# A weight stream in DRAM: tiles laid out by pairs in place of each partition's whole stream

**Profiler page.** One profiled execution on the slowest core, in us unless ns is written; L12 is line 12 of the kernel. 1 busy time (PEld: TensorE's weight loads), 2 busy tenths in 40 slices (PEclk: granted clock), 3 DMA queues, 4 the chain that ended last, 5 costly groups with the idle time before them and its releaser, 6 DMA issues.

```text
span 489.1 us, 4277 instructions; the slowest of 8 cores (487.0 to 489.1 us)
## 1 busy us (share of the span) xinstructions
PE 404.8 (83%) x1651; PEld 267.9 (55%) x1651; DVE 328.3 (67%) x322; ACT 186.3 (38%) x198; POOL 5.3 (1%) x26
## 2 busy tenths in 40 slices
PE   3884876596869659897799799987899999999992
PEld 3832322242324214685587578765688776776780
DVE  0464267434626551785999888788877798997974
ACT  1500020000000002764657744535666866775201
POOL 4000000000000000000000000000000000000000
PEclk9997988888879798999899999998999999999996
DMA  8999999999999999999999999999999999999963
GB/s 240 322 338 340 343 338 342 328 347 336 339 343 346 331 342 344 338 337 336 338 344 340 336 347 322 343 336 343 345 340 336 344 339 350 332 346 328 327 217 86
DMA packets 13423, 159.80 MB, mean 327 GB/s; under 512 B 1494, under 2 KB 1622, under 8 KB 2780
## 3 DMA queue, kind: packets, MB, share of 16 engines
q1 hardware_dynamic: 12816, 157.03, 94.7%
q10 hardware_dynamic: 588, 2.51, 1.7%
HBM read 158.49 MB, written 1.05 MB: 326 GB/s over the span
## 4 chain that ended last, share of the span: by engine, by line
DMA 54%; PE 23%; DVE 13%; ACT 4%; issue 3%; SPq 1%; DVEq 0%; ACTq 0%
DMA raw<-w_stream 54%; DVE lo L618 5%; PE ps L914 5%; PE ps L865 4%; DVE raw L595 4%; ACT hi L437 4%; PE ps L926 3%; PE ps L860 3%; PE ps L861 3%; PE ps L1090 2%; PE ps L916 1%; SPq L375 1%; DVE arena L672 1%; PE ps L877 1%; PE ps L919 1%
## 5 line engine op out<-in xcount | busy, mean ns | idle before, releaser
L618 DVE TENSOR_TENSOR lo<-raw,hi 128x2048 fp32r<-128x2048 f32 x72 | 163.6, 2287 | 52.5 <-ACT hi L437 52.5
L437 ACT CAST hi<-raw 128x2048 fp32r<-128x2048 f32 x72 | 135.1, 1906 | 100.4 <-DMA raw<-w_stream 99.6
L595 DVE CUSTOM_DVE_ANT_0 raw<-raw,c,columns_sb 128x2048 f32<-128x2048 f32 x47 | 110.3, 2348 | 85.9 <-DMA raw<-w_stream 79.1
L914 PE MATMUL ps<-raw,x_in 128*128 128x512 f32 x128 | 76.8, 756 | 44.6 <-DVE x_in L635 25.9
L860 PE MATMUL ps<-hi,u_own 128*128 128x512 f32 x224 | 92.4, 413 | 12.4 <-ACT hi L437 12.3
L861 PE MATMUL ps<-hi,u_own 128*128 128x512 f32 x224 | 89.1, 398 | 0.0
L914 PEld LDWEIGHTS ps<-raw,x_in 128*128 128x128 f32 x128 | 29.7, 244 | 85.7 <-issue 62.6
L865 PE MATMUL ps<-lo,u_own 128*128 128x512 f32 x224 | 63.6, 406 | 7.0 <-DVE lo L618 6.7
L860 PEld LDWEIGHTS ps<-hi,u_own 128*128 128x128 f32 x224 | 43.0, 192 | 27.3 <-issue 9.7
L458 ACT CAST u_own<-x_in 128x128 fp32r<-128x128 f32 x16 | 4.8, 298 | 129.8 <-DVE x_in L635 129.8
L865 PEld LDWEIGHTS ps<-lo,u_own 128*128 128x128 f32 x224 | 41.3, 191 | 23.1 <-DVE lo L618 15.2
(11 more groups left out here) (127 smaller groups left out, 272.9 us busy)
## 6 DMA issues: line engine op xcount, KB each, us to landing
raw<-w_stream SPq DMA_DIRECT2D x66, 2048.0 KB, 16.3
raw<-w_stream SPq DMA_DIRECT2D x14, 1024.0 KB, 15.1
x_in<-xt ACTq DMA_DIRECT2D x2, 1024.0 KB, 16.8
raw<-w_stream SPq DMA_DIRECT2D x3, 512.0 KB, 7.5
arena<-w_grp SPq DMA_DIRECT2D x1, 1024.0 KB, 17.1
out<-z SPq DMA_DIRECT2D x3, 256.0 KB, 4.2
raw<-w_stream SPq DMA_DIRECT2D x2, 256.0 KB, 6.9
out<-z ACTq DMA_DIRECT2D x1, 256.0 KB, 5.6
```

Of the source, the lines that this page charges most:

```text
L437: nc.scalar.copy(hi[:, m % HI], raw[:, slot(("w", m))]).then_inc(w_hi, 1)
L595: nc.vector.tensor_tensor_reduce(out=tile, in0=tile, in1=c2[:], scale=0.5, scalar=bias[:, n:n + 1], op0=ALU.mult, op1=ALU.add, accum_out=m ...
L618: nc.vector.tensor_tensor(lo[:, s], raw[:, s], hi[:, m % HI].bitcast(F32), ALU.subtract).then_inc(w_lo, 1)
L914: nc.tensor.matmul(ps[:, bank], u_full[:, k, T:], raw[:, s, n * NB:(n + 1) * NB], start=k == 0, stop=k == NK - 1)
```

**Old kernel.**

- time, median of 3 runs: 484.98 us (484.88 to 485.18)
- profiled execution, slowest core: span 489.1 us
- spans of the 8 cores in it: 487.0 to 489.1 us
- TensorE, matmuls: 404.8 us busy, 83%
- VectorE: 328.3 us busy, 67%
- ScalarE: 186.3 us busy, 38%
- DMA: 159.80 MB, mean 327 GB/s
- q1, the queue of the weights: 94.7% of 16 engines' span

**Reference program.**

```python
mod = silu(c) @ w_ada + b_ada                       # w_ada 2048 x 6144
shift, scale, gate = split(mod, 3)
u = x * (1 + scale) + shift                         # x 1024 x 2048
h = u @ w_in                                        # w_in 2048 x 8704 (N_IN)
p_in, p_gate, q, k, v, a_gate, g_merge = split(h)
y_pool = pool_mixer(p_in, w_pool_grp, pool_scale) * silu(p_gate)
y_attn = sliding_window_attention(q, k, v, sinks) * silu(a_gate)
g_pool, g_attn = split(sigmoid(g_merge), 2)
merged = g_pool * (y_pool @ w_pool_up) + g_attn * (y_attn @ w_attn_up)
out = merged @ w_out
return layernorm(ALPHA * x + gate * out, ln_g, ln_b)
```

**Patch.** Before, `w_stream` has the shape (partition, tile, column): each partition's 148 rows of 8 KB follow one another, and the rows of one tile in two neighbouring partitions lie 148 x 8 KB apart. After, it has the shape (pair, partition, tile of the pair, column): the 128 rows of a pair, 16 KB each, follow one another and make 2 MB in one piece. The slices of the transfers change with it. The order of the tiles, the transfers, their sizes and their waits are the same.

```diff
                     if n % 2 == 0:
                         slot_free(n)
                         slot_free(n + 1)
-                        sp.dma_start(raw[:, n % RAW:n % RAW + 2], w_stream[:, n:n + 2]
+                        sp.dma_start(raw[:, n % RAW:n % RAW + 2], w_stream[n // 2]
                                      ).then_inc(pair_landed[n // 2 % PAIRS], 16)
...
                 if tile == ("w", NW - 1):
-                    sp.dma_start(raw[:, n % RAW, 0:FRONT], w_stream[:, n, 0:FRONT]).then_inc(landed[alone(n) % RAW], 16)
+                    sp.dma_start(raw[:, n % RAW, 0:FRONT], w_stream[n // 2, :, n % 2, 0:FRONT]).then_inc(landed[alone(n) % RAW], 16)
                 elif tile == ("mod", 3 * NK - 1):
                     for i in range(LAST_PARTS):
-                        sp.dma_start(raw[:, n % RAW, part_cols(i)], w_stream[:, n, part_cols(i)]
+                        sp.dma_start(raw[:, n % RAW, part_cols(i)], w_stream[n // 2, :, n % 2, part_cols(i)]
                                      ).then_inc(part_landed[i], 16)
                     w = SLOT_OF["w", NW - 1]
                     for h in range(2):
-                        sp.dma_start(raw[:, w % RAW, half_cols(h)], w_stream[:, w, half_cols(h)]
+                        sp.dma_start(raw[:, w % RAW, half_cols(h)], w_stream[w // 2, :, w % 2, half_cols(h)]
                                      ).then_inc(half_landed[h], 16)
                 else:
-                    sp.dma_start(raw[:, n % RAW], w_stream[:, n]).then_inc(landed[alone(n) % RAW], 16)
+                    sp.dma_start(raw[:, n % RAW], w_stream[n // 2, :, n % 2]).then_inc(landed[alone(n) % RAW], 16)
...
     w_stream = flat(np.stack([w_mod[n] if kind == "mod" else by_stage[WEIGHTS[n][0]](*WEIGHTS[n][1:])
-                              for kind, n in STREAM], axis=1))
+                              for kind, n in STREAM]).reshape(-1, 2, P, TILE).transpose(0, 2, 1, 3))
```

**Outcome.** New time over old: 1.0186, so slower.

The changed kernel takes 494.08 us (492.15 to 501.4) against 484.93 us in the same session: ratio 1.0186, 95% interval 1.0167 to 1.0205, 9.15 us slower. The prediction said 484.6 us in a range of 481.0 to 487.5. A program on all eight cores has some slower executions, whatever the kernel; times are medians of all executions of a kernel, this one's 501.4 us among them, and ratios leave the slow ones out.

A forecast was written before the change was run, and what follows sets the result against it. The weight stream was taken as the bound: 155.2 MB at 340 GB/s are 456 us, and an unchanged rate keeps 485.0 us. Between that and 1.7 us back, nearer no change, it predicted 484.6 us, range 481.0 to 487.5.

The forecast's parts named there:

- the stream bounds the kernel: Between 50 and 450 us the weight stream's DMA engines, busy 0.99 to 1.00 at 337 to 340 GB/s, set the time.
- the rate is the engines' own pace: Weight stream: 340 GB/s is mostly set by the DMA engines, not DRAM; at the same rate the time stays 485.0 us.
- neighbouring rows might shorten each read a little: Weight stream: adjoining rows raise the rate by, say, 0.5% over 350 us, giving 1.7 us back; faster by over 0.2%: chance 0.33.
- The way to the slower side: Weight stream: rows at a power of two collide in DRAM, rate falls 1%, costing 4.6 us: 489.6 us; slower: chance 0.22.

**Why the prediction was wrong.**

**The main cause.** The weights come in transfers of 2 MB, a pair of tiles each, as 128 rows of 16 KB. The change puts the rows of a pair 16 KB apart in DRAM without a gap, and so laid out the reads take longer in the mean. With 4 KB of padding behind each row and nothing else altered, the changed kernel takes 486.8 us in place of 494.1 to 494.6 (ratio to before 1.0039 in place of 1.0186 to 1.0195). With the same room put between the pairs and the rows left 16 KB apart it takes 496.98 us. Bytes, transfers, waits and the count of reads (8448 of 16 KB on each core) are the same in all of them, and only addresses in DRAM differ. That the reads collide in the DRAM fits this, but no trace looks inside it.

**That the stream bounds the kernel: right.** Nearly the whole loss is in the stream. These figures compare the changed kernel with before in two executions at their kernels' usual times, 494.3 and 485.0 us. Its last transfer is issued at 471.3 us instead of 462.5, 8.8 us later, and the slowest core's span grows from 483.3 to 492.5 us, by 9.2 us. The times of all packets, summed and divided by 16 engines, grow from 465.3 to 474.7 us in the mean of the cores: 6.4 us in the 16 KB reads (8448 / 16 of them an engine, each 12 ns longer, 768.4 against 756.3 ns), 2.1 us in the small pieces of 2 and 4 KB near the end, and 0.9 us in all the rest.

**That the rate is the engines' own pace: wrong, and this is the step that failed.** The prediction took a DMA share of 0.99 to 1.00 and a rate of 337 to 340 GB/s, whatever the compute engines did, for a limit of the engines, which a layout in DRAM could not touch. A steady rate at full share says only that some read is always under way, and the layout alone moved the time by 1.9%. The single reads had the hint: the shortest 16 KB read takes 608 ns, 26.9 GB/s for an engine or 431 GB/s for sixteen (16384 B / 608 ns x 16), while the mean of before is 756 to 767 ns. The mean read takes about a quarter more than the shortest, and the 16 engines are busy one read after another, so on average a read does not go at the best pace of an engine. What the longer ones wait for no trace shows; that it moves with the layout the times show. The Trainium skill, HBM Reference, section Specifications (TRN2), states that the two cores of a pair share a stack, with an effective 358 GB/s each when both stream and about 425 alone; here, with all eight cores reading, those of before hold 342 to 344 GB/s from 50 to 450 us (337 to 340 in the first, long execution), 4 to 6% below the first figure. No run here had one core alone, so the second is not shown.

**That neighbouring rows might shorten each read a little: half right, and of no use.** The median read did fall, from 675 to 641 ns, but the mean rose from 756 to 768 ns. Reads over 1500 ns went from 18 to 130 on each core, and they alone make this up: the mean of all other reads is 754 ns in both. The medians and means compare the two executions at usual times; in the first pair of profiled executions, whose spans lie 1.3 us apart, the mean is 767 ns in both. From 50 to 450 us the cores of the changed kernel run at 334 to 342 GB/s, in halves of 200 us, against 342 to 344 before and 341 to 344 with the padded rows.

**The way to the slower side: right in its direction, half its size, and one word too wide.** It said that rows at a power of two collide, lose 1% of the rate and give 489.6 us, and it got too little weight: a chance of 0.22 for anything slower, and a range up to 487.5 us that left its own 489.6 out. The loss is 1.9%. But a power of two is not enough for it: with rows 256 KB apart the kernel takes 484.99 us (ratio 0.9997), with rows 64 KB apart 486.98 us (1.0036). Nor does the distance alone order the times: rows 20 KB apart, far closer than 64 KB, lose no more (486.8 us, 1.0039). The Trainium skill, DMA: Bandwidth & Descriptors, section Latency and other measured facts, reports slow copies at row pitches of 512 KB and more that are powers of two, and advises to pad the pitch by a few KB or to lay tiles out contiguously. Its padding of 4 KB is borne out here (486.8 against 494.6 us). Tiles laid out contiguously are the slow case here beside pitches of 256 and 1184 KB, and the measurement decides for this kernel; no run here had a pitch of 512 KB or more in a power of two, so whether they would beat that is not shown.

**What stays open.** Whether the loss needs rows that adjoin without a gap or only a distance that is a small power of two: the padding of 4 KB removes both at once, and no run had rows 32 KB apart, or a gap between rows at another small distance. Whether and where in the DRAM the reads collide, and whether it would be the reads of one core's 16 engines or those of two cores that share a stack, was not tried. The 0.4% that the padded rows and the rows 64 KB apart both keep has no cause shown; in the 99th percentile of the 16 KB reads the first still has a longer tail (1486 ns, before 1340), the second not (1324 ns) but a higher mean (764 ns, before 756). The mean does not settle it either: it is 760 ns with the padded rows and with the rows 256 KB apart, which lose nothing.

**What to carry to other kernels.**

A contiguous block in DRAM isn't by itself the safe layout for a stream that keeps the DMA engines busy: with all eight cores reading, try each partition's rows well apart (256 KB and 1184 KB were equal here), or each row padded by 4 KB, which left 0.4%. Before calling a stream limited by its engines, compare the mean time of a read with the shortest of the same size; here the mean lay a quarter above it, and the layout moved the rate. And take a profile of before whose own span fits its time: the first one here was some 6 us longer than the next (489.1 against 483.3 us) and would have put the loss at 1.3 us.

**What the runs showed of the hardware.**

- The median of the 16 KB reads and their tail move against each other: with rows 16 or 20 KB apart the median is 621 to 641 ns and the 99th percentile 1486 to 1698 ns, at 256 KB they are 711 and 1285 ns. The mean differs by 9 ns at most among these (760 to 769), and the time by 2.5%.
- Behind each row of 16 KB, 4 KB of padding is worth 7.8 us of 494.6; 512 KB behind each pair of 2 MB is worth nothing.
- The cores spread more with the rows of a pair 16 KB apart: the eight spans of one execution lie within 3.7 us before (479.6 to 483.3), within 6.0 us with the change (486.5 to 492.5) and within 10.0 us with 512 KB behind each pair (484.5 to 494.5). Since the time is that of the slowest core, part of the loss is spread: with the change the mean of the spans grows by 8.1 us, the longest by 9.2.
